# Loading the weights of a decoder step from two DMA queues: even pieces by SyncE, odd ones by ScalarE

## The chip, the cores and the metric

The kernel runs on all 8 cores of one Trainium2 chip. Every core runs the same program on its own rows, and every core reads all the weights. The metric is the device time in microseconds of the slowest core. The profile shows one execution on the slowest core.

## What is computed

One layer of a decoder step in fp32. Each core has 43 rows (33 prompt positions, 2 halo rows, 8 sample rows). In the reference, cut to what matters here:

```python
h = rmsnorm(x, g_mix_pre)
p = h @ w_in                                   # 2048 x 4352, then pooling, short conv, chunk gating
mix = jnp.concatenate([ya, yb, yc], axis=-1) @ w_out          # 2048 x 2048
x = x + rmsnorm(mix, g_mix_post)
a = rmsnorm(x, g_ffn_pre) @ up                 # 2048 x 11264
gate, val = jnp.split(a, 2, axis=-1)
gc, new = causal_conv(gate, prev, cw)
f = (jax.nn.gelu(gc + cb, approximate=True) * val) @ down     # 5632 x 2048
x = x + rmsnorm(f, g_ffn_post)
```

The weights are 47.7 million numbers, 191 MB in fp32, and each core reads them once.

## The kernel before

**Pieces.** All four weight matrices are cut on the host into 182 pieces of 128 partitions x 2048 numbers, 1 MiB each, in the order of use: pieces 0 to 33 are `w_in`, 34 to 49 `w_out`, 50 to 137 `w_up` (11 chunks of 8 pieces, four for the gate columns, then four for the value columns), 138 to 181 `w_down`. The last five (from `FINE` = 177) are loaded in 14 parts of half or quarter a piece.

**The way of a piece.** SyncE (SP) issues the DMA of piece p into slot p % 8 of the tile `raw` (line 311) after it has waited that `lo_done` has reached p - 7, which means that piece p - 8 has been split and its slot is free (line 310). The whole loading is SP's program, in order of p. ScalarE (ACT) waits for the landing, and for `piece_used`, and writes the rounded upper part, `w_hi` (4 slots, line 619). VectorE (DVE) subtracts it and writes the rest, `w_lo` (3 slots, line 856), which adds one to `lo_done`. TensorE (PE) waits for `lo_done` and multiplies both parts (lines 358 and 359). The split of the upper part is "hi(p)" below, that of the rest "lo(p)".

**What stands between the splits.** The programs of ACT and DVE are written out by hand: a call `split(first, last)` handles some pieces, and between calls stand the evictions of the accumulators, the norms (squares, roots, reciprocals), the gated convolution of each chunk (lines 1096 to 1115), the gelu (line 788) and the second splits of activations. Between `w_out` and `w_up` (pieces 50 to 60) stands the longest serial part: mean, root, `x1`, its turning and splitting. Loads are not part of ACT's program in this kernel. GpSimd (POOL) issues a few small stores and two loads of gains on its own queue.

**Layout in HBM.** Piece p is stored so that four interleaved groups of its 128 rows, 8 KB each, land on partitions in order (`interleaved`); this is the same for every piece.

Of the kernel before, what the change touches and what calls it, by code (L numbers as in the profile page):

```python
# [76 lines left out]
FINE = PIECES - 5  # L77
# [5 lines left out]
NB = ND + 1  # L83
RAW, HI, LO = 8, 4, 3
GROUP = 4


V_PRE, V_FFN, V_NORM = 0, KD, 2 * KD
# [16 lines left out]
def build():  # L105
# [32 lines left out]
    def weights(p):  # L138
        for src, first in ((w_down, P_DOWN), (w_up, P_UP), (w_out, P_OUT), (w_in, 0)):
            if p >= first:  # L140
                return src[p - first]

    def interleaved(p):

        return weights(p).rearrange("(j g) c -> g j c", j=GROUP)

# [18 lines left out]
    def sb(name, shape, where=None, plus=0, dt=F32):  # L165
        return nc.alloc_sbuf_tensor_at(name, shape, dt, offset=at[where or name] + 32 * -(-plus // 8))

    raw = sb("raw", [P, RAW, PIECE])
# [57 lines left out]
    with ExitStack() as ctx:  # L226
        def sem(name):
            return ctx.enter_context(nc.semaphore(name))
# [4 lines left out]
        landed = [sem(f"landed{i}") for i in range(RAW)]  # L233
        part_landed = [sem(f"part_landed{i}") for i in range(len(PARTS))]
        hi_done, lo_done, piece_used = sem("hi_done"), sem("lo_done"), sem("piece_used")
# [43 lines left out]
        def part_cols(part):  # L279

            a, n = PARTS[part]
            return slice(a * C, (a + n) * C)
# [22 lines left out]
        @block.sync  # L305
        def _(sp):
            def load(p):

                if p >= RAW:
                    sp.wait_ge(lo_done, p - RAW + 1)  # L310
                sp.dma_start(raw[:, p % RAW, :],
                             interleaved(p)).then_inc(landed[p % RAW], 16)

            sp.dma_start(xt[:, :, :].rearrange("p k t -> p (k t)"), x_t).then_inc(xt_in, 16)
            sp.dma_start(vecs[:, :], vecs_d).then_inc(vecs_in, 16)
            for p in range(2):
                load(p)
            sp.dma_start(xxt[:, :, :].rearrange("p k t -> p (k t)"), xx_t).then_inc(xxt_in, 16)
            load(2)
            sp.dma_start(consts[0:NX, 0:K_Z], consts_d[0:NX, 0:K_Z]).then_inc(consts_in, 16)  # L320
            sp.dma_start(consts[0:SR, K_Z:K_ALL], consts_d[0:SR, K_Z:K_ALL]).then_inc(consts_in, 16)
            for p in range(3, 9):
                load(p)

            sp.wait_ge(x_summed, 1)
            sp.dma_start(p_sb[NM:NM + PH, X0:X0 + POOL_W], pool_hist).then_inc(pool_hist_in, 16)
            sp.dma_start(ws[0:LOW, 0, :, :].rearrange("p h q -> p (h q)"), ws_d[0:LOW, :]).then_inc(ws_in, 16)
            sp.dma_start(ws[0:NX, 1, :, :].rearrange("p h q -> p (h q)"), ws_d[LOW:LOW + NX, :]).then_inc(ws_in, 16)
            sp.dma_start(bias_row[:, :], bias_d).then_inc(bias_in, 16)
            sp.dma_start(norm_rows[32:MR, :], sgu_norm.to_broadcast([MR - 32, SGU_W])).then_inc(norm_in, 16)  # L330
            for p in range(9, 20):
                load(p)

            sp.wait_ge(early_lo, 2)
            sp.dma_start(z_sb[NM:NM + CH, :], conv_hist).then_inc(conv_hist_in, 16)
            for p in range(20, FINE):
                load(p)
            for p in range(FINE, PIECES):
                sp.wait_ge(lo_done, p - RAW + 1)
                for part in PARTS_OF[p - FINE]:  # L340
                    o = part_cols(part)
                    sp.dma_start(raw[:, p % RAW, o],
                                 interleaved(p)[:, :, o]).then_inc(part_landed[part], 16)
            for n in range(ND):
                sp.wait_ge(y_done, n + 1)
                sp.dma_start(y_out[:, n * C:(n + 1) * C], f_sum[:, n * C:(n + 1) * C]).then_inc(y_stored, 16)
            sp.wait_ge(y_stored, 16 * ND)
            sp.wait_ge(stored, 16 * 3)
            sp.wait_ge(xa_stored, 16 * 3)
# [3 lines left out]
        def _(pe):  # L353
# [14 lines left out]
            def in_piece(p):  # L368
                i = min(p // KQ, IN_CHUNKS)
                cols = in_cols(i)[1]  # L370
                kts = PIECE // cols
                k0 = (p - KQ * i) * kts

                if p == 0:
                    pe.wait_ge(early_lo, 1)
                if p == in_end(0) + 1:
                    pe.wait_ge(early_lo, 2)
                if i in V_PARTS and k0 == 0:
                    pe.wait_ge(x_copied, i)
                if k0 == 0 and i >= 2:  # L380
                    pe.wait_ge(p_done, i - 1)
                pe.wait_ge(lo_done, p + 1)
                for kt in range(kts):
                    k = k0 + kt
                    first, last = k == 0, k == KD - 1
                    ins = halves(acc[i % 2][0:SM, 0:cols], cols, a1[:, k, :], p, kt, cols, first, last)
                    if i in V_PARTS:

                        at_col, _, w = V_PARTS[i]
                        bank = acc[2 + i - V0 // C][0:NX, 0:w]  # L390
                        lo0 = kt * cols + at_col
                        hi, lo = w_hi[:, p % HI, lo0:lo0 + w], w_lo[:, p % LO, lo0:lo0 + w]
                        pe.matmul(bank, ax_hi[:, k, :], hi, start=first, stop=False)  # L393
                        pe.matmul(bank, ax_hi[:, k, :], lo, start=False, stop=False)  # L394
                        ins = pe.matmul(bank, ax_lo[:, k, :], hi, start=False, stop=last)  # L395
                ins.then_inc(piece_used, 1)
# [214 lines left out]
        def _(act):  # L611
            def split(first, last):

                for p in range(first, last + 1):
                    act.wait_ge(landed[p % RAW], 16 * (p // RAW + 1))

                    if p >= HI:
                        act.wait_ge(piece_used, p - HI + 1)
                    act.activation(w_hi[:, p % HI, :], raw[:, p % RAW, :], ACT.Copy).then_inc(hi_done, 1)  # L619

            def root(m, n, rows, count):
                act.wait_ge(mean_done, count)
                act.activation(small[0:rows, m + n:m + 2 * n], small[0:rows, m:m + n],
                               ACT.Sqrt).then_inc(root_done, 1)
# [13 lines left out]
            act.wait_ge(gained, 1)  # L638
            act.activation(a1[:, :, 0:NM], xg[:, :, :], ACT.Copy).then_inc(early_hi, 1)
            split(0, 1)  # L640
            root(M_X, 1, SM, 1)
            act.wait_ge(xxt_in, 16)
            act.activation(sq_x[:, :, :], xxt[:, :, :], ACT.Square).then_inc(x_squared, 1)
            split(2, 2)
            act.wait_ge(gained, 2)
            act.activation(ax_hi[:, :, :], xxt[:, :, :], ACT.Copy).then_inc(early_hi, 1)

            def in_low(i):

                cols = in_cols(i)[1]  # L650
                act.wait_ge(piece_used, in_end(i) + 1)
                if i == 0:
                    act.wait_ge(factor_done, 1)
                if i >= 2:
                    act.wait_ge(p_done, i - 1)
                act.activation(half[0:NM, i % 2, 0:cols], acc[i % 2][LOW:SM, 0:cols], ACT.Copy,
                               scale=small[LOW:SM, M_X + 3:M_X + 4]).then_inc(low_out, 1)
                if i in V_PARTS:

                    _, v0, w = V_PARTS[i]  # L660
                    act.wait_ge(factor_done, 2)
                    act.activation(vx[0:NX, v0:v0 + w], acc[2 + i - V0 // C][0:NX, 0:w], ACT.Copy,
                                   scale=small[0:NX, M_XX + 3:M_XX + 4]).then_inc(vx_done, 1)
# [9 lines left out]
            for n in range(ND):  # L673
                split(n + 3, n + 3)
                x_rows(n)
# [711 lines left out]
```

## Time and profile before

| | |
|---|---|
| median of 3 runs | 593.87 us (593.05 to 595.43) |
| the profiled execution, its own time | 591.22 us |
| its span on the slowest core | 589.6 us (cores from 587.5 to 589.6) |
| DVE / PE / ACT busy | 83% / 77% / 69% of the span |
| bytes moved by DMA | 193.87 MB, mean 329 GB/s |

How to read it: the span runs from the first to the last instruction of the slowest core; the execution's own time is 1.6 us more. A busy share is an average over the span. The mean share of the 16 DMA engines and the rate in GB/s are given for slices of the span. The chain is followed back from the last instruction, at each step to what released it.

### The profile page before, as it was taken

Reading aid. Unit: us, or ns where it says so; the run is one execution under the profiler, and the core shown is the slowest. Engines: PE = TensorE matmul, PEld = TensorE weight load, DVE = VectorE, ACT = ScalarE, POOL = GpSimd, SP = SyncE. Lnnn points to the kernel's source line nnn. Section 1 sums busy time; section 2 is a strip of 40 time slices with the busy share of each in tenths; the row PEclk is TensorE's granted clock in tenths of the full one; section 3 lists DMA queues with packets and bytes.
Section 4 is the critical chain, followed back from the end, with each engine's and each line's share of the span. In section 5 each row is a group of like instructions: output and inputs, shape, how many; then the busy total and the mean of one; then the engine's idle time right before and its main releaser. Section 6 shows DMA issues by size and latency. Waiting matters only on the chain.

```text
span 589.6 us, 6739 instructions; the slowest of 8 cores (587.5 to 589.6 us)
## 1 busy us (share of the span) xinstructions
PE 456.8 (77%) x2012; PEld 328.4 (56%) x2012; DVE 487.7 (83%) x465; ACT 404.6 (69%) x320; POOL 11.0 (2%) x28
## 2 busy tenths in 40 slices
PE   4699989888875977878769787697776976776674
PEld 4577758665543655655546555465554644444563
DVE  2776698999789999998888888889888778786886
ACT  4765785866796778667666667666675776666764
POOL 2010000100000000000000000000000000000000
PEclk9999987989896989989888898989989899999997
DMA  8999999999999999999999999999999999999991
GB/s 236 336 336 342 339 345 333 341 336 346 345 337 334 338 341 345 338 337 340 342 342 346 342 336 341 348 335 347 340 338 337 341 337 345 347 335 337 340 277 53
DMA packets 28999, 193.87 MB, mean 329 GB/s; under 512 B 3576, under 2 KB 3849, under 8 KB 6308
## 3 DMA queue, kind: packets, MB, share of 16 engines
q1 hardware_dynamic: 28660, 193.24, 96.7%
q8 instruction: 17, 0.28, 0.3%
q0 software_dynamic: 304, 0.21, 0.1%
q14 instruction: 18, 0.15, 0.1%
HBM read 192.85 MB, written 0.58 MB: 328 GB/s over the span
## 4 chain that ended last, share of the span: by engine, by line
DMA 52%; PE 16%; DVE 14%; ACT 8%; issue 8%; SPq 1%; DVEq 0%; ACTq 0%
DMA raw<-w_up 22%; DMA raw<-w_down 17%; DVE w_lo L856 10%; DMA raw<-w_out 9%; ACT w_hi L619 7%; PE acc L358 5%; PE acc L359 5%; DMA raw<-w_in 3%; PE acc L395 1%; PE acc L393 1%; PE acc L394 1%; DVE gate_y L1110 1%; PE tp L358 1%; ACT junk L737 1%; DVE gate_y L1108 0%
## 5 line engine op out<-in xcount | busy, mean ns | idle before, releaser
L856 DVE TENSOR_TENSOR w_lo<-raw,w_hi 128x2048 fp32r<-128x2048 f32 x177 | 401.6, 2289 | 78.8 <-ACT w_hi L619 55.8
L619 ACT ACTIVATE w_hi<-raw 128x2048 fp32r<-128x2048 f32 x177 | 336.4, 1911 | 127.6 <-DMA raw<-w_up 48.3
L358 PE MATMUL acc<-w_hi,mix 128*112 128x512 f32 x416 | 179.8, 432 | 59.6 <-DVE w_lo L856 58.5
L359 PE MATMUL acc<-w_lo,mix 128*112 128x512 f32 x416 | 173.4, 417 | 0.0
L358 PEld LDWEIGHTS acc<-w_hi,mix 128*112 128x112 f32 x416 | 78.3, 188 | 106.8 <-issue 84.9
L358 PE MATMUL acc<-w_hi,h_st 128*112 128x512 f32 (+1 forms) x176 | 65.9, 384 | 34.3 <-DVE w_lo L856 34.3
L359 PEld LDWEIGHTS acc<-w_lo,mix 128*112 128x112 f32 x416 | 78.7, 189 | 21.8
L358 PE MATMUL acc<-w_hi,a 128*122 128x512 f32 (+1 forms) x144 | 60.6, 423 | 11.2 <-DVE w_lo L856 11.1
L359 PE MATMUL acc<-w_lo,h_st 128*112 128x512 f32 (+1 forms) x176 | 63.4, 370 | 0.0
L358 PEld LDWEIGHTS acc<-w_hi,h_st 128*112 128x112 f32 x176 | 31.2, 177 | 54.5 <-issue 48.4
L359 PE MATMUL acc<-w_lo,a 128*122 128x512 f32 (+1 forms) x144 | 59.1, 413 | 0.0
L358 PEld LDWEIGHTS acc<-w_hi,a 128*122 128x122 f32 x144 | 29.5, 205 | 20.6 <-issue 14.4
L359 PEld LDWEIGHTS acc<-w_lo,h_st 128*112 128x112 f32 x176 | 31.3, 178 | 6.0
L359 PEld LDWEIGHTS acc<-w_lo,a 128*122 128x122 f32 x144 | 29.6, 206 | 5.4
L773 ACT ACTIVATE gate_sb<-acc,small 112x512 f32<-112x512 f32 x11 | 7.5, 686 | 19.0 <-PE acc L359 16.8
L1110 DVE SCALAR_TENSOR_TENSOR gate_y<-tp,vecs_sb,gate_y 128x43 f32<-128x43 f32 x88 | 17.0, 256 | 2.3
L632 ACT ACTIVATE w_hi<-raw 128x512 fp32r<-128x512 f32 (+1 forms) x14 | 11.3, 814 | 4.7 <-DMA raw<-w_down 4.5
L865 DVE TENSOR_TENSOR w_lo<-raw,w_hi 128x512 fp32r<-128x512 f32 (+1 forms) x14 | 12.4, 918 | 1.7 <-ACT w_hi L632 1.6
L365 PE MATMUL tp<-ones,sq_m 128*122 128x1 f32 x32 | 6.7, 345 | 8.7 <-ACT sq_m L637 8.7
L358 PE MATMUL tp<-w_hi,h_st 128*112 128x256 f32 x44 | 11.7, 298 | 1.8 <-DVE w_lo L865 1.7
L548 PEld LDWEIGHTS tp<-consts_sb,val_sb 112*128 112x128 f32 x88 | 11.5, 191 | 1.1
L539 PEld LDWEIGHTS tp<-consts_sb,gate_sb 112*128 112x128 f32 x88 | 11.5, 191 | 1.1
(146 smaller groups left out, 281.4 us busy)
## 6 DMA issues: line engine op xcount, KB each, us to landing
raw<-w_up SPq DMA_DIRECT2D x88, 1024.0 KB, 19.3
raw<-w_down SPq DMA_DIRECT2D x39, 1024.0 KB, 20.1
raw<-w_in SPq DMA_DIRECT2D x34, 1024.0 KB, 16.2
raw<-w_out SPq DMA_DIRECT2D x16, 1024.0 KB, 18.3
raw<-w_down SPq DMA_DIRECT2D x6, 512.0 KB, 19.6
raw<-w_down SPq DMA_DIRECT2D x8, 256.0 KB, 17.6
xxt<-xx_t SPq DMA_DIRECT2D x1, 640.0 KB, 13.7
xt<-x_t SPq DMA_DIRECT2D x1, 464.0 KB, 4.3
```

The source lines that it names most:

```text
L358: pe.matmul(bank, lhs, hi, start=first, stop=False)
L359: return pe.matmul(bank, lhs, lo, start=False, stop=last)
L365: ins = pe.matmul(tp[0][0:SM, 0:1], sq_m[:, k, :], ones[:, 0:1], start=k == 0, stop=k == KD - 1)
L393: pe.matmul(bank, ax_hi[:, k, :], hi, start=first, stop=False)
L539: ins = pe.matmul(tp[c % 2][:, j * NZ:(j + 1) * NZ], gate_sb[0:SR, c % 2, j * P:(j + 1) * P], consts[0:SR, K_Z:K_Z + NZ], start=True, stop ...
L548: ins = pe.matmul(tp[2 + c % 2][:, j * NR:(j + 1) * NR], val_sb[0:SR, c % 2, j * P:(j + 1) * P], consts[0:SR, K_SUM:K_SUM + NR], start=Tru ...
L619: act.activation(w_hi[:, p % HI, :], raw[:, p % RAW, :], ACT.Copy).then_inc(hi_done, 1)
L632: act.activation(w_hi[:, p % HI, o], raw[:, p % RAW, o], ACT.Copy).then_inc(hi_done, 1)
L773: act.activation(gate_sb[0:SR, c % 2, :], acc[up_bank(c, 0)][0:SR, :], ACT.Copy, scale=small[0:SR, S_R2:S_R2 + 1]).then_inc(gate_out, 1)
L856: dve.tensor_tensor(w_lo[:, p % LO, :], raw[:, p % RAW, :], w_hi[:, p % HI, :].bitcast(F32), ALU.subtract).then_inc(lo_done, 1)
L865: dve.tensor_tensor(w_lo[:, p % LO, o], raw[:, p % RAW, o], w_hi[:, p % HI, o].bitcast(F32), ALU.subtract).then_inc(lo_done, 1)
L1110: ins = dve.scalar_tensor_tensor(out=y, in0=zi, scalar=wi, in1=y, op0=ALU.mult, op1=ALU.add)
```

## The change

From piece 20 to piece 176 SP issues only the even pieces, each with the wait it had. After hi(p), ACT looks at q = p + 6: if q is odd, above 20 and below 177, ACT waits that `lo_done` has reached q - 7 (which is p - 1: the rest of piece p - 2 is written), and issues the DMA of piece q on its own queue. These are the 78 pieces 21, 23, ... 175; SP keeps 79 even ones (20 to 176), the first 20 and the 14 parts of the last five. A slot of `raw` is always filled by the same issuer from piece 20 on, since 8 is even.

```diff
+TWO_FROM, ACT_AHEAD = 20, 6
...
-            for p in range(20, FINE):
+            for p in range(TWO_FROM, FINE, 2):
                 load(p)
...
                     act.activation(w_hi[:, p % HI, :], raw[:, p % RAW, :], ACT.Copy).then_inc(hi_done, 1)
+                    q = p + ACT_AHEAD
+                    if TWO_FROM < q < FINE and q % 2 == 1:
+
+                        act.wait_ge(lo_done, q - RAW + 1)
+                        act.dma_start(raw[:, q % RAW, :], interleaved(q)).then_inc(landed[q % RAW], 16)
```

## Rows read from the trace of the kernel before

**Rows 1.** The page: its first line.

```profile
span 589.6 us, 6739 instructions; the slowest of 8 cores (587.5 to 589.6 us)
```

**Rows 2.** The page: DMA share and rate in 40 slices, packets, and the main queue.

```profile
DMA  8999999999999999999999999999999999999991
GB/s 236 336 336 342 339 345 333 341 336 346 345 337 334 338 341 345 338 337 340 342 342 346 342 336 341 348 335 347 340 338 337 341 337 345 347 335 337 340 277 53
DMA packets 28999, 193.87 MB, mean 329 GB/s; under 512 B 3576, under 2 KB 3849, under 8 KB 6308
...
q1 hardware_dynamic: 28660, 193.24, 96.7%
```

**Rows 3.** Busy time of the engines by stretch, with DMA share and rate last.

```profile
core 7: us, PE busy (x) PEld busy (x) DVE busy (x) ACT busy (x) POOL busy (x), PEclk, DMA share, GB/s
...
50.00:100.00 50.00, 47.13 (x218) 36.58 (x217) 39.39 (x35) 33.13 (x28) 0.52 (x1) 0.90 1.00 338
...
150.00:205.00 55.00, 40.69 (x151) 26.25 (x151) 48.88 (x50) 43.77 (x49) 0.49 (x1) 0.88 1.00 339
...
300.00:440.00 140.00, 108.48 (x451) 77.21 (x450) 121.15 (x141) 95.48 (x69) 0.00 (x0) 0.91 1.00 341
440.00:550.00 110.00, 80.12 (x311) 50.93 (x309) 87.51 (x57) 74.72 (x52) 0.58 (x1) 0.98 1.00 340
550.00:589.60 39.60, 24.32 (x176) 21.40 (x176) 30.14 (x36) 22.57 (x29) 0.00 (x0) 0.92 0.66 210
```

**Rows 4.** The page: the chain that ended last, by engine.

```profile
DMA 52%; PE 16%; DVE 14%; ACT 8%; issue 8%; SPq 1%; DVEq 0%; ACTq 0%
```

**Rows 5.** The chain in order of time, around 473 us: start, duration, what.

```profile
473.50 19.37 DMA raw<-w_down
493.01 1.92 ACT w_hi L619
495.09 2.30 DVE w_lo L856
```

**Rows 6.** All waits: SP's longest.

```profile
SPq L310 <- DVE w_lo L856: 427.5, 168, 9.4
```

**Rows 7.** The tile raw: durations in ns (min/median/max), who waited, time to landing.

```profile
L619 ACT ACTIVATE w_hi<-raw x177: 1891/1913/1923, 11.6 to 561.4; 128x2048 fp32r<-128x2048 f32 x177
L856 DVE TENSOR_TENSOR w_lo<-raw,w_hi x177: 2273/2292/2294, 13.6 to 563.5; 128x2048 fp32r<-128x2048 f32 x177
L311 SPq DMA_DIRECT2D raw<-w_up x88: 534/535/536, 152.8 to 420.1; - x88
...
L342 SPq DMA_DIRECT2D raw<-w_down x14: 534/755/3678, 543.8 to 563.7; - x14
...
  ACT w_hi L619: 109.8, 107
...
DMA to landing us min/median/max: 9.5/19.5/28.0
```

**Rows 8.** DMA issues: queue, size, median us from issue to landing.

```profile
raw<-w_in SPq DMA_DIRECT2D x34, 1024.0 KB, 16.2
...
ffn<-tail POOLq DMA_DIRECT2D x1, 88.0 KB, 6.3
...
pool_p<-p_sb POOLq DMA_DIRECT2D x1, 30.0 KB, 6.0
```

**Rows 9.** ACT in order of time, between w_out and w_up.

```profile
181.88 3.71 ACT L619 ACTIVATE w_hi<-raw 128x2048 fp32r<-128x2048 f32 x2
...
192.82 3.70 ACT L619 ACTIVATE w_hi<-raw 128x2048 fp32r<-128x2048 f32 x2
```

**Rows 10.** DVE in order of time, the same stretch.

```profile
177.47 2.28 DVE L856 TENSOR_TENSOR w_lo<-raw,w_hi 128x2048 fp32r<-128x2048 f32 x1
...
187.43 2.28 DVE L856 TENSOR_TENSOR w_lo<-raw,w_hi 128x2048 fp32r<-128x2048 f32 x1
...
191.29 2.29 DVE L856 TENSOR_TENSOR w_lo<-raw,w_hi 128x2048 fp32r<-128x2048 f32 x1
```

## The prediction

> **What bounds the kernel now.** I read the slices first, then the stretches, the chain, and last the waits of the three engines that a piece passes. The reader is to see in the slices that the DMA engines are busy from the second slice to the 38th, at 333 to 348 GB/s [rows 2], and in the stretches that this share is 1.00 whatever the compute engines do: 338 GB/s while PE is busiest, 339 in the serial part between `w_out` and `w_up`, 341 and 340 in the long stages [rows 3]. The main queue alone fills 96.7% of 16 engines' span [rows 2]. So the transfers never pause, and their rate, not their start, sets the time: a piece of 1.049 MB at 341 GB/s takes 3.08 us, against 1.91 us for hi and 2.29 us for lo [rows 7]. The chain says the same in another form: over half of it is DMA [rows 4], and where it runs steadily it goes round one slot of `raw`: 19.4 us of transfer, 1.9 of hi, 2.3 of lo, 24.0 us until the next transfer of that slot starts [rows 5]. Eight slots in 24.0 us are 3.0 us a piece, the same rate. It would be wrong to read the 19.4 us as a latency that a second queue could cut: with the engines at 1.00 it is mostly a queue of some 19.5 / 3.08 = 6.3 pieces.
>
> **SP's side, removed.** 78 issues of 0.535 us [rows 7] are 41.7 us off SP's queue. SP waits 427.5 us for free slots [rows 6] and issues as soon as one is free, so nothing of this was on the path: gain 0. The remaining even loads, the 14 parts and the stores of y stand in the same order behind each other; an even load has no odd one ahead of it, which was issued before it was free anyway. POOL's stores have a queue of their own and are not passed.
>
> **ACT's side, added.** 78 waits and 78 issues. No DMA issue of ACT is in this trace. The nearest row is SP's for the same transfer, 0.535 us, the same to 2 ns in the 88 loads of `w_up`; the other end is 3.68 us, the longest issue in the tail, where SP issues 14 part loads within 20 us [rows 7]. I take 0.535: ACT's queue would hold at most three or four pieces at a time, fewer than SP's eight slots in steady work that never lengthened an issue. That is 41.7 us of ACT's queue. ACT idles 109.8 us in 107 waits for landings [rows 7], about one wait for each piece in the long stages; in 300 to 440 us it is busy 95.5 of 140 us, and 23 odd issues add 12.3 us, leaving 32 [rows 3]. In the densest stretch, 150 to 205 us, it is busy 43.8 of 55 and gets 9 issues, 4.8 us [rows 3]. So ACT stays under the DMA's pace; on the path 0. With the tail's median, 0.755, it would be 59 us and still hidden. With 3.68 us each, ACT would need 1.91 + 1.84 = 3.75 us a piece, more than 3.08: some 155 pieces x 0.67 = 104 us worse, near 698. The 88 issues of `w_up`, made with up to eight pieces outstanding and never over 0.536, leave that end a hundredth, which stands in the last tenths that the range may leave out.
>
> **The added wait.** After hi(p), p odd, ACT waits for lo(p - 2). Steadily, lo(p - 2) has ended before hi(p) starts (lo of a piece ends 4.5 us after its landing [rows 5], two pieces are 6.2 us apart), so the wait is empty. Where DVE has a convolution to do it may come one lo late, 2.29 us at most [rows 7]. Behind the wait stand hi(p + 1) and the evictions; for hi(p + 1) DVE has no use until lo(p) is done, and PE waits for lo. Cost 0, upper end 2.29 us once per chunk, itself hidden while transfers are queued.
>
> **The loads leave later.** An odd piece left at the end of lo(q - 8); now it leaves after hi(q - 6). Steadily: hi(p) to hi(p + 6) is six pieces, 18.4 us; less 1.9 of hi it leaves 16.5 us for the transfer, against the 19.4 of the row: 5.4 pieces in flight for odd loads, 6.3 for even ones, on average about half a piece fewer. The worst place is the serial part. In order of p, the splits of these rows are hi(52) and hi(53) at 181.88, hi(55) as the second at 192.82 [rows 9], and lo(51), lo(52) and lo(53) [rows 10]. lo(51) ends at 179.75 and lo(52) only at 189.7, so before, SP issued piece 59 at 179.8 and nothing for ten us, three pieces' time, and the share stayed 1.00 [rows 3]. After, 59 leaves when hi(53) ends, 185.6 [rows 9], 5.8 us later. At 181 us pieces 54 to 59 are outstanding or due; without 59 there are five, of which 1.5 are moved by 185.6; then 59 joins, and 60 at 189.7 as before, with about three in flight. 61 leaves after hi(55), at 194.7 instead of 193.6 [rows 9, 10]. The engines don't run dry: cost 0, upper end 5.8 us if they did.
>
> **Two rings share the engines.** POOL's stores of 30 and 88 KB landed in 6.0 and 6.3 us while pieces on SP's queue needed 16 to 20 [rows 8]: another queue is not served behind SP's but beside it. So a piece at the head of each queue moves at half rate, and the two tend to land closer together, with up to one piece's time (3.1 us) between the order of use and the order of landing. Slots cover that. It can cost once, at the end, 0 to 3.1 us; since the last five pieces all come on SP's queue behind 176, and 175 leaves some three pieces earlier, I take 0.
>
> **Sum.** SP's issues 0, ACT's issues 0, the added wait 0, the later loads 0, the two rings 0, against the profiled execution: 591.2 us (span 589.6 [rows 1] and 1.6 around it). The runs' median is 2.65 us above that execution, so I predict **594.0 us** for the changed kernel's median. What remains unknown is the rate of the mixture, for which no row exists. From 60 to 550 us one per cent of rate is 4.9 us. The slices bound it: 333 (-2.3%, +11.8 us) and 348 (+2.1%, -9.9 us) against 341 [rows 2, 3]. These are short swings of a single queue, so both ends are far for a lasting change; I take no change, since in every stretch, with few and many slots free, the rate is 338 to 341 [rows 3].
>
> **Rivals.**
> - *The rate rises a little.* An engine's waits for memory are partly filled by the other queue's packets; half the way to the best slice, 1%, gives 589 us. For it: single slices reach 348 [rows 2], so neither the engines nor memory stop at 341. Against: the share is already 1.00, with no pause between packets to fill, and all eight cores end within 2.1 us of each other [rows 1], as if one limit held them. Chance 0.20.
> - *The rate rises to a ceiling above this one.* With the best slice's 348 GB/s throughout, 584 us. For and against as above, only that a lasting 2% is farther. Chance 0.07. The Trainium skill, HBM Reference, section Access, puts each core's share at about 358 GB/s when both cores of a pair stream; by that figure, as an estimate, the 490 us at 341 would become 467 and the kernel 571 us. No row here reaches 358.
> - *The rate falls.* Every engine then alternates between rows of two pieces 1 MiB or more apart, in the whole stretch where both queues run. If HBM serves that worse, a loss of 1.2% is 6 us, 600 us; the worst slice's rate gives 606. It decides from 0.6%, under 339 GB/s on average, as it has no slack to eat. For it: slices under 337 do occur with the engines full, so memory can be slower than the engine. Against: before, up to six pieces stood in the queue, and the rate was the same in every stretch. Chance 0.20.
> - *ACT holds the loads back.* Its program order delays odd pieces at each eviction or root; if in the serial part and around the chunks the odd pieces come too late, ACT waits for one while even ones lie ready in slots. Place: 180 to 210 us; it decides when under about one piece is in flight. Price 5.8 us there, 600 us, and 603 with 3.1 at the end. Against: three in flight at the worst point. Chance 0.05.
> - *It changes nothing because it does not do what it says*: ACT's transfers go in the same ring as SP's. Same time; held in the forecast.
>
> **How the numbers follow.** About 0.5% (3 us) is what a measurement of this kernel can tell from no change. No change within that: 0.48. Faster 0.20 + 0.07 = 0.27. Slower 0.20 + 0.05 = 0.25. The range takes in both slice bounds, 584 to 605, and leaves out some of the ceiling case, the worst of the falling rate and of ACT's issues; the forecast's own range is 591 to 597.
>
> **What would show it.** Right: a second hardware queue with some 82 MB beside SP's 111 MB; DMA share 1.00 and 338 to 341 GB/s in the same stretches; ACT's issues at 0.54 us, with its waits for landings down from 109.8 us by up to 42; SP's wait for slots longer, since it issues half. Transfers near 16 us for odd and 20 for even pieces. Wrong: long stretches whose rates are 2 GB/s or more off these; a share below 1.00 near 185 us; ACT's issues longer than a microsecond; PE's or DVE's idle time growing for lo that waits on an odd piece while the next even one has landed.

## The result, and the profile after

The changed kernel takes 596.49 us (median of 9 runs, 594.68 to 597.63), the kernel before 593.74 us in the same comparison: ratio 1.0043, 95% interval 1.0030 to 1.0055. It is slower, by a little less than the 0.5% that the prediction called its bound, and 2.5 us above the predicted 594.0.

The page of the changed kernel: span, slices, queues, and the lines that tell the two queues' transfers apart:

```profile
span 595.7 us, 6739 instructions; the slowest of 8 cores (592.0 to 595.7 us)
...
DMA  8999999999999899999999999999999999999991
GB/s 223 337 338 332 341 329 341 335 336 344 338 339 336 272 319 345 340 345 338 338 332 341 339 341 339 335 340 340 339 342 341 335 328 344 343 344 341 334 301 55
...
q1 hardware_dynamic: 17428, 111.45, 55.8%
q10 hardware_dynamic: 11232, 81.79, 40.6%
...
raw<-w_out SPq DMA_DIRECT2D x8, 1024.0 KB, 20.5
raw<-w_out ACTq DMA_DIRECT2D x8, 1024.0 KB, 15.4
```

The change did what it says: 81.8 MB go by a second hardware queue. Against [rows 2], the reader is to see one place: slice 14 (194 to 209 us) is at 272 GB/s and slice 15 at 319. Before, no slice between the second and the 38th was under 333, and after, all the others in that stretch are at 328 or more. In the transfers' times there is a difference that the mean hides: an odd `w_out` piece, issued by ACT, lands 15.4 us after its issue, an even one 20.5.

The same by stretch, the kernel before first, then the changed one (columns as in [rows 3]):

```profile
20.00:180.00 160.00, 137.07 (x625) 99.73 (x623) 132.18 (x95) 114.19 (x90) 6.61 (x11) 0.95 1.00 340
...
190.00:200.00 10.00, 9.77 (x41) 6.87 (x41) 9.28 (x12) 7.73 (x10) 0.00 (x0) 0.97 1.00 342
200.00:210.00 10.00, 8.97 (x43) 6.49 (x42) 9.22 (x13) 8.79 (x6) 0.00 (x0) 1.00 1.00 338
210.00:230.00 20.00, 16.13 (x71) 11.74 (x70) 18.33 (x15) 15.00 (x13) 0.00 (x0) 0.91 1.00 340
230.00:550.00 320.00, 243.96 (x998) 167.90 (x996) 271.11 (x269) 219.29 (x155) 0.58 (x1) 0.95 1.00 341
```

```profile
20.00:180.00 160.00, 140.58 (x615) 102.43 (x614) 125.79 (x89) 109.13 (x83) 7.68 (x11) 0.90 1.00 338
...
190.00:200.00 10.00, 8.48 (x34) 6.46 (x35) 8.86 (x18) 8.41 (x15) 0.49 (x1) 0.59 0.79 275
200.00:210.00 10.00, 9.55 (x41) 6.50 (x40) 9.28 (x9) 7.82 (x7) 0.00 (x0) 1.00 0.98 296
210.00:230.00 20.00, 16.05 (x71) 11.91 (x70) 18.17 (x23) 15.14 (x12) 0.00 (x0) 0.91 0.99 329
230.00:550.00 320.00, 248.80 (x1008) 172.89 (x1007) 271.55 (x271) 220.69 (x157) 0.58 (x1) 0.93 1.00 339
```

Worked out from these rates: from 190 to 210 us, 67 and 42 GB/s less for ten us each are 3.2 us of transfer; 210 to 230 is another 0.6; the long stretches, 2 GB/s less each, are 0.9 and 1.9. The sum, 6.6 us, is near the 6.1 us between the two spans. But only 2.75 us of those 6.1 are the change, by the medians; the profiled execution of the kernel before lay 2.65 us under its median, and the changed kernel's 0.7 over its own. The dip alone is about as large as the change. It is there on the other cores too: over 190 to 230 us the mean of all eight loses 2.7 us of transfer. The 2 GB/s are within what single executions differ by. In the run below that has only the last three odd pieces on ACT, nearly all of this stretch comes by one queue, and its slowest core shows the same 339:

```profile
230.00:550.00 320.00, 245.76 (x988) 170.57 (x987) 265.56 (x266) 215.69 (x153) 0.58 (x1) 0.92 1.00 339
```

Why the dip is there, ACT shows (start, duration, what; in brackets the idle time before and what ended it). First hi(49) of the kernel before, then the changed kernel:

```profile
168.57 1.91 ACT L619 ACTIVATE w_hi<-raw 128x2048 fp32r<-128x2048 f32 x1 [0.54 <-DMA raw<-w_out]
```

```profile
173.11 1.92 ACT L620 ACTIVATE w_hi<-raw 128x2048 fp32r<-128x2048 f32 x1 [0.55 <-DMA raw<-w_out]
174.29 0.54 ACTq L625 DMA_DIRECT2D raw<-w_up  x1
...
175.55 1.90 ACT L620 ACTIVATE w_hi<-raw 128x2048 fp32r<-128x2048 f32 x1
...
189.22 1.91 ACT L620 ACTIVATE w_hi<-raw 128x2048 fp32r<-128x2048 f32 x1
189.43 0.54 ACTq L625 DMA_DIRECT2D raw<-w_up  x1
```

In the changed kernel these are hi(48) at 173.1, just landed, hi(49) at 175.6 without a wait, and hi(52) at 189.2, which was at 181.9 before [rows 9]. Piece 48, an even one, landed at 173.0 us and 165.2 before, 7.8 us late; piece 49 was only 2 us late and had to wait for it. On the mean of the eight cores lo(49) ended 5.9 us late, while the bytes moved by then were behind by about 1 us only (both worked out from the transfers' landings and ends in the trace). The serial part between `w_out` and `w_up` then began 7 us late, with `w_up` pieces already in the slots. It gives back no slot for its ten us, and this time the transfers in flight did not last: at 201 us two pieces were outstanding on this core, where five were before.

### The profile page after: what moved, and what is told of

It reads as the page before. It is cut to its first block, busy times and chain, and to the rows that moved or that the text cites. A ratio compares the mean times of both kernels' runs of the same rounds, so it can differ in the third digit from the quotient of the medians.

```text
span 595.7 us, 6739 instructions; the slowest of 8 cores (592.0 to 595.7 us)
## 1 busy us (share of the span) xinstructions
PE 468.0 (79%) x2012; PEld 337.7 (57%) x2012; DVE 486.6 (82%) x465; ACT 404.8 (68%) x320; POOL 12.1 (2%) x28
## 4 chain that ended last, share of the span: by engine, by line
DMA 56%; PE 17%; DVE 12%; issue 7%; ACT 6%; ACTq 1%; SPq 1%; DVEq 0%
DMA raw<-w_up 30%; DMA raw<-w_down 17%; DVE w_lo L862 8%; DMA raw<-w_out 7%; PE acc L359 6%; ACT w_hi L620 5%; PE acc L360 5%; DMA raw<-w_in 3%; PE acc L394 1%; PE acc L395 1%; PE acc L396 1%; ACTq L625 1%; DVE gate_y L1116 1%; PE tp L359 1%; PE tp L451 0%
## 5 line engine op out<-in xcount | busy, mean ns | idle before, releaser
L359 PE MATMUL acc<-w_hi,mix 128*112 128x512 f32 x416 | 181.8, 437 | 60.9 <-DVE w_lo L862 58.9
L360 PE MATMUL acc<-w_lo,mix 128*112 128x512 f32 x416 | 175.2, 421 | 0.0
L359 PEld LDWEIGHTS acc<-w_hi,mix 128*112 128x112 f32 x416 | 79.5, 191 | 108.3 <-issue 85.8
L359 PE MATMUL acc<-w_hi,h_st 128*112 128x512 f32 (+1 forms) x176 | 69.4, 404 | 28.6 <-DVE w_lo L862 28.0
L360 PE MATMUL acc<-w_lo,h_st 128*112 128x512 f32 (+1 forms) x176 | 67.2, 392 | 0.0
L359 PEld LDWEIGHTS acc<-w_hi,h_st 128*112 128x112 f32 x176 | 33.3, 189 | 47.8 <-issue 40.2
L359 PEld LDWEIGHTS acc<-w_hi,a 128*122 128x122 f32 x144 | 30.3, 211 | 21.3 <-issue 15.4
L360 PEld LDWEIGHTS acc<-w_lo,h_st 128*112 128x112 f32 x176 | 33.4, 190 | 7.4
L359 PE MATMUL tp<-w_hi,h_st 128*112 128x256 f32 x44 | 11.5, 294 | 1.1 <-DVE w_lo L871 1.1
L549 PEld LDWEIGHTS tp<-consts_sb,val_sb 112*128 112x128 f32 x88 | 11.5, 191 | 1.1
L540 PEld LDWEIGHTS tp<-consts_sb,gate_sb 112*128 112x128 f32 x88 | 11.5, 191 | 1.1
## 6 DMA issues: line engine op xcount, KB each, us to landing
raw<-w_up SPq DMA_DIRECT2D x44, 1024.0 KB, 19.1
raw<-w_up ACTq DMA_DIRECT2D x44, 1024.0 KB, 18.2
raw<-w_out SPq DMA_DIRECT2D x8, 1024.0 KB, 20.5
raw<-w_out ACTq DMA_DIRECT2D x8, 1024.0 KB, 15.4
```

The lines of the kernel that those rows point to most:

```text
L359: pe.matmul(bank, lhs, hi, start=first, stop=False)
L360: return pe.matmul(bank, lhs, lo, start=False, stop=last)
L540: ins = pe.matmul(tp[c % 2][:, j * NZ:(j + 1) * NZ], gate_sb[0:SR, c % 2, j * P:(j + 1) * P], consts[0:SR, K_Z:K_Z + NZ], start=True, stop ...
L549: ins = pe.matmul(tp[2 + c % 2][:, j * NR:(j + 1) * NR], val_sb[0:SR, c % 2, j * P:(j + 1) * P], consts[0:SR, K_SUM:K_SUM + NR], start=Tru ...
```

## The experiments

Three theories stood at the start. **A, order:** the new queue is empty when it starts, so its first piece overtakes some of those that wait in SP's queue, and pieces needed first land late. **B, rate:** two queues mixed move fewer bytes a second. **C, late issue:** ACT issues odd pieces too late around the serial part. **D**, added later: each issue or wait on ACT costs something. Every ratio is against the kernel before on the same chip.

**Where the two queues begin and end.** The start at 50, and an end at 50:

```diff
-TWO_FROM, ACT_AHEAD = 20, 6
+TWO_FROM, ACT_AHEAD = 50, 6
...
+            for p in range(20, TWO_FROM):
+                load(p)
             for p in range(TWO_FROM, FINE, 2):
                 load(p)
```

> Two queues only from piece 50 on (63 odd pieces on ACT). Theory A (order): in the changed kernel piece 21 overtook 18 to 20, from there on the even pieces landed 2 to 4 us after the odd ones that follow them, so that lo(49) ended some 6 us late and the serial part met full slots; the loss lies before piece 50. A expects lo(49) as in the kernel before (172 to 174 us), no slice under 330 GB/s around 200 us, and the time within 0.2% of before. Rival B (the rate of two queues mixed is lower): 63/78 of the loss stays, ratio about 1.003. Rival C (ACT issues late in the serial part): the dip at 195 to 205 us stays, ratio about 1.004.

Measured: 1.0069 (1.0057 to 1.0082). A's first form, that the loss lies before piece 50, is wrong, and so is the forecast of no dip. But C is not the only one left: the trace shows that piece 51, issued at 155.6 us, landed at 166.8, before 48 and 49 (167.4 and 173.9), which had been issued 8 to 11 us earlier. The overtaking had moved with the switch, and now hit the last pieces of `w_out` directly.

```diff
-TWO_FROM, ACT_AHEAD = 20, 6
+TWO_FROM, TWO_TO, ACT_AHEAD = 20, 50, 6
...
-            for p in range(TWO_FROM, FINE, 2):
+            for p in range(TWO_FROM, TWO_TO, 2):
+                load(p)
+            for p in range(TWO_TO, FINE):
                 load(p)
...
-                    if TWO_FROM < q < FINE and q % 2 == 1:
+                    if TWO_FROM < q < TWO_TO and q % 2 == 1:
```

> Two queues only for pieces 20 to 49 (15 odd ones on ACT), from piece 50 on all loads by SP, as before. Theory A (order) expects the whole loss: lo(49) near 178 us, the dip near 200 us at under 330 GB/s, ratio 1.003 to 1.006. Rival B (mixed rate) expects a fifth of it, ratio 1.001. Rival C (late issue in the serial part) expects no dip there and ratio 1.000, since 59 is issued by SP as soon as lo(51) is done.

Measured: 1.0023 (1.0012 to 1.0034). Between the theories' numbers; its cores tell more than its time. Busy times from 200 to 210 us, cores 1, 2, 3, 6 and 7 in this order:

```profile
200.00:210.00 10.00, 8.85 (x38) 5.80 (x36) 9.39 (x7) 6.82 (x5) 0.00 (x0) 1.00 0.93 297
...
200.00:210.00 10.00, 8.98 (x43) 6.50 (x42) 9.28 (x13) 8.81 (x6) 0.00 (x0) 1.00 1.00 353
...
200.00:210.00 10.00, 8.69 (x36) 5.66 (x35) 9.38 (x6) 7.67 (x5) 0.00 (x0) 1.00 0.99 283
...
200.00:210.00 10.00, 8.97 (x43) 6.51 (x42) 9.27 (x10) 8.82 (x7) 0.00 (x0) 1.00 1.01 358
...
200.00:210.00 10.00, 9.23 (x41) 6.51 (x40) 9.38 (x6) 8.47 (x6) 0.00 (x0) 1.00 0.96 301
```

On cores 1, 3 and 7 the even pieces from 30 to 48 landed 3 to 4 us after the odd ones that follow them, lo(49) ended at 177 to 179 us, and the dip is there, with one queue alone running in it: C is out as its cause. On cores 2 and 6 even and odd landed in turn, lo(49) ended at 173 to 174, and there is no dip; their 353 and 358 GB/s, above the 341 of the steady stretches, come while the neighbouring core (3 and 7) is the one that dips. The other three lie between (lo(49) at 175 to 176 us, 320 to 359 GB/s). The same program falls either way, core by core; the spans are 591.6, 589.2 and 590.7 us against 586.9 and 588.2.

**Late issue alone, one queue.**

```diff
             for p in range(20, FINE):
+                if p % 2 == 1:
+                    sp.wait_ge(hi_done, p - 5)
                 load(p)
```

> Everything on SP's queue in order, but each odd piece q from 21 to 175 is issued only after hi(q - 6), as late as ACT issues it in the changed kernel; the even one behind it waits too. Theory A (order) expects no loss, lo(49) at 172 to 174 us, ratio under 1.001, as the order of landing stays that of use. Rival C (late issue) expects the dip and a ratio of 1.004 or more, since even pieces are held as well. Rival B expects 1.000.

Measured: 1.0005 (0.9996 to 1.0014). From 180 to 210 us its slowest core:

```profile
180.00:190.00 10.00, 6.35 (x27) 4.95 (x28) 9.07 (x22) 8.12 (x16) 0.49 (x1) 0.55 1.01 339
190.00:200.00 10.00, 9.57 (x40) 6.33 (x39) 9.43 (x10) 7.82 (x8) 0.00 (x0) 1.00 1.01 351
200.00:210.00 10.00, 8.92 (x41) 6.31 (x40) 9.16 (x16) 8.82 (x7) 0.00 (x0) 1.00 1.00 341
```

C has fallen. Here an odd piece waits for the end of hi(q - 6), which is later than ACT issues it in the changed kernel (there mostly while hi(q - 6) runs or before it), the even ones are held behind them, and there is no dip.

**Two queues from the start of the kernel.**

```diff
-            for p in range(3, 9):
+            for p in (4, 6, 8):
                 load(p)
...
+            for q in (1, 3, 5, 7):
+                act.dma_start(raw[:, q % RAW, :], interleaved(q)).then_inc(landed[q % RAW], 16)
             act.wait_ge(xt_in, 16)
```

with SP's other loops, and ACT's condition, over even and odd pieces from 8 on.

> Two queues from the first piece: SP issues the even pieces, ACT 1, 3, 5 and 7 at its start and the odd ones from 9 on after hi(q - 6). Both queues start empty, so no piece overtakes a backlog. Theory A (order) expects even and odd to land in turn (even first), lo(49) within 2 us of before, hardly a dip, and a ratio of at most 1.002, though the first pieces share the rate and land up to 3 us later. Rival B (mixed rate) expects at least the changed kernel's 1.0043. Rival C expects the dip near 200 us and 1.004.

Measured: 1.0103 (1.0090 to 1.0117), a miss for A as put: the queues were not level at the start. SP had `x_t` and the vectors to load first, and ACT's four pieces went in at 1.1 us:

```profile
1.07 3.10 ACTq L641 DMA_DIRECT2D raw<-w_in  x4
...
18.78 3.71 ACT L619 ACTIVATE w_hi<-raw 128x2048 fp32r<-128x2048 f32 x2 [4.48 <-DMA raw<-w_in]
```

hi(0) began at 18.8 us on this core, and at 11.6 in the kernel before (the L619 line of [rows 7]), as 1, 3, 5 and 7 had the engines beside it. It is overtaking again, at the most serial place of all, and that reading came after the run.

**Three pieces alone.** ACT's condition and SP's loop go by a list; everything else stays on SP:

```diff
-TWO_FROM, ACT_AHEAD = 20, 6
+ACT_AHEAD = 6
+ON_ACT = (51, 53, 55)
...
-            for p in range(TWO_FROM, FINE, 2):
-                load(p)
+            for p in range(20, FINE):
+                if p not in ON_ACT:
+                    load(p)
...
-                    if TWO_FROM < q < FINE and q % 2 == 1:
+                    if q in ON_ACT:
```

> Only pieces 51, 53 and 55 are issued by ACT (after hi(45), hi(47), hi(49)), all others by SP. Theory A in its second form: a piece on the empty queue overtakes the pieces that wait in SP's queue; overtaking costs time where it delays 46 to 49, the last of w_out, on which the serial part waits. A expects 49 to land near 174 us instead of 168, lo(49) near 178, under 330 GB/s between 190 and 210 us, and nearly the whole loss of the start at 50: ratio 1.004 to 1.007 from 3 pieces. Rival B (mixed rate) and a rival D (a cost for each issue or wait on ACT) expect 3/63 of that loss: 1.000.

Measured: 1.0056 (1.0044 to 1.0068), from 3 pieces of 177. Transfers issued from 140 to 165 us on its slowest core, two of the three by ACT, then its rates, then ACT:

```profile
raw<-w_out SPq DMA_DIRECT2D x4, 1024.0 KB, 21.4
raw<-w_up SPq DMA_DIRECT2D x3, 1024.0 KB, 24.4
raw<-w_up ACTq DMA_DIRECT2D x2, 1024.0 KB, 11.5
```

```profile
190.00:200.00 10.00, 9.64 (x39) 7.26 (x38) 9.07 (x20) 8.65 (x16) 0.00 (x0) 0.64 0.82 272
200.00:210.00 10.00, 8.96 (x37) 5.89 (x37) 9.39 (x6) 7.86 (x6) 0.00 (x0) 1.00 0.96 280
```

```profile
162.68 1.91 ACT L622 ACTIVATE w_hi<-raw 128x2048 fp32r<-128x2048 f32 x1 [1.76 <-PE acc L362]
162.75 0.54 ACTq L627 DMA_DIRECT2D raw<-w_up  x1
...
168.84 1.91 ACT L622 ACTIVATE w_hi<-raw 128x2048 fp32r<-128x2048 f32 x1 [3.28 <-DMA raw<-w_out]
...
174.19 1.91 ACT L622 ACTIVATE w_hi<-raw 128x2048 fp32r<-128x2048 f32 x1 [2.83 <-DMA raw<-w_out]
```

Pieces on the empty queue needed 11.5 us, those in SP's queue 21.4 and 24.4. hi(48) and hi(49), the second and third split in the last fence, waited 3.3 and 2.8 us for their landings, and hi(49) began at 174.2 us. The dip follows, as deep as in the changed kernel. When piece 51 was issued, five pieces were outstanding on SP's queue on every core, and it landed before three of them. B and D, which expected 1.000, can't explain it. What no run shows is the same order of landing made on one queue; so order is shown together with the second queue that causes it, and not by itself.

**The start at 60**, after the serial part (the first diff with `TWO_FROM` 60):

> Two queues from piece 60 on: 58 odd pieces on ACT, the first (61) issued after hi(55), when the serial part is over. Theory A expects lo(49) as before (172 to 174 us), overtaking that delays only pieces that have 3 to 5 us in their buffers, and a ratio of 1.000 (0.9985 to 1.0015). Rivals B and D expect 58/63 of the loss of the start at 50, 1.006.

Measured: 1.0047 (1.0035 to 1.0059). A miss for A's second form: hi(49) on time, hardly a dip (316 GB/s from 190 to 200 us on the slowest core, 309 on its neighbour, none on the other six), and yet 2.7 us lost. From piece 60 on even pieces landed 1 to 3 us after the odd ones that follow them, to the end, on every core (20.2 us from issue to landing against 15.1 from 250 to 500 us on the slowest). The last landing came no later than before, to within 0.2 us on the mean of the cores, but the end 2.5 us later: the time between the two was 10.6 us before, within 0.2 on every core, and is 12.9 here. So there is a second place.

**The sides swapped**, ACT even, SP odd:

```diff
-TWO_FROM, ACT_AHEAD = 20, 6
+TWO_FROM, ACT_AHEAD = 19, 6
...
-            for p in range(TWO_FROM, FINE, 2):
+            for p in range(TWO_FROM + 2, FINE, 2):
...
-                    if TWO_FROM < q < FINE and q % 2 == 1:
+                    if TWO_FROM < q < FINE and q % 2 == 0:
```

> The changed kernel with the sides swapped from piece 20: ACT issues the even pieces (20 to 176), SP the odd ones. Theory A: the queue that holds the backlog at the start lands late, now the odd one, to which 49, the last piece before the serial part, belongs, so lo(49) is a further 2 to 4 us late: 180 to 184 us, ratio at least that of the changed kernel, 1.005 to 1.010. Rivals B and D see no difference between the sides: 1.004.

Measured: 1.0068 (1.0054 to 1.0081). The side did change: the odd pieces from 31 to 49, now SP's, landed 6 to 9 us after the even ones before them, instead of 3. The ratio is in A's range, but lo(49) ended at 175 to 179 us, not 180 to 184. The changed kernel was not run on this chip and its interval touches this one, so the ratio tells nothing apart.

**A gap around the serial part:** `ON_ACT = (*range(21, 34, 2), *range(61, FINE, 2))`, 65 pieces.

> Two queues for pieces 20 to 34 and from 60 on; 35 to 59 all on SP's queue: 65 of the 78 pieces stay on ACT. Theory A expects the order to be right again by piece 42, lo(49) at 172 to 175 us, no dip near 200 us, and a ratio of 1.000 (up to 1.0015). Rivals B and D expect 65/78 of the changed kernel's loss, 1.0036.

Measured: 1.0046 (1.0033 to 1.0059). Missed like the start at 60, which has the same end: six of eight cores had lo(49) at 173 us and no dip. On cores 2 and 3 lo(49) ended at 177 and 178 us for another reason: the order was right again, but their granted clock was 0.77 and 0.81 from 110 to 180 us, where the other six had 0.95 to 0.98, and their splits were late long before (lo(24) ended at 106 and 110 us, at 102 before the change). By 180 us core 2 had moved 60.0 MB and core 3 58.1 (59.4 before the change), and from 190 to 200 us core 2 dips while core 3 does not:

```profile
190.00:200.00 10.00, 9.72 (x34) 7.27 (x33) 9.07 (x17) 8.27 (x17) 0.00 (x0) 0.63 0.82 268
...
190.00:200.00 10.00, 9.68 (x36) 7.33 (x36) 9.06 (x19) 8.52 (x16) 0.00 (x0) 0.63 0.98 369
```

This fits the account above: a serial part that starts late leads to a dip where the bytes are on time, and not where they are as late as the splits. It is one core each, and they are neighbours, so it is no more than a hint.

**The end.** `ON_ACT = (171, 173, 175)`, the last three odd pieces alone:

> Only pieces 171, 173 and 175 are issued by ACT. They overtake 167 to 170, 172 and 174 on SP's queue. Theory A expects the last landing unchanged, 170 landed 4 to 8 us late, and 1.5 to 3 us more between the last landing and the end: ratio 1.0025 to 1.005 from 3 pieces. Rivals B and D expect 1.000.

Measured: 1.0037 (1.0023 to 1.0051), again from 3 pieces. Transfers issued from 520 to 550 us, and ACT at the end of its slowest core, then ACT of the kernel before:

```profile
raw<-w_down SPq DMA_DIRECT2D x5, 1024.0 KB, 26.3
raw<-w_down ACTq DMA_DIRECT2D x3, 1024.0 KB, 11.4
```

```profile
548.14 1.91 ACT L622 ACTIVATE w_hi<-raw 128x2048 fp32r<-128x2048 f32 x1 [3.50 <-DMA raw<-w_down]
...
563.60 5.50 ACT L622 ACTIVATE w_hi<-raw 128x2048 fp32r<-128x2048 f32 x3
...
577.80 4.27 ACT L640 ACTIVATE w_hi<-raw 128x512 fp32r<-128x512 f32 x8
586.07 0.38 ACT L738 ACTIVATE half<-tp 48x256 f32<-48x256 f32 x1 [4.01 <-PE tp L362]
```

```profile
561.40 1.91 ACT L619 ACTIVATE w_hi<-raw 128x2048 fp32r<-128x2048 f32 x1 [1.27 <-DMA raw<-w_down]
...
574.66 5.16 ACT L632 ACTIVATE w_hi<-raw 128x512 fp32r<-128x512 f32 x8 [0.80 <-DMA raw<-w_down]
581.61 0.38 ACT L730 ACTIVATE half<-tp 48x256 f32<-48x256 f32 x1 [1.79 <-PE tp L359]
```

hi(176) is the last of the three splits at 563.6, so about 567.2 us, against 561.4 before. The last parts are split back to back and end at 582.1 us, 2.2 us after the 579.8 of before, and then the eviction waits 4.0 us for PE instead of 1.8: splits and matmuls that should have been done before the last landing are done after it. The two make the 4.5 us between the last evictions. That compares the run's worst core with an execution that lay 2.6 us under this chip's median for the kernel before. On the mean of its eight cores the time from the last landing to the end is 12.3 us, 1.7 more than the 10.6 of before, and this chip's medians differ by 2.0 us.

**Neither place.** `ON_ACT = tuple(range(61, 150, 2))`, 45 pieces:

> Two queues only for pieces 60 to 150: 45 odd pieces (61 to 149) on ACT, everything else on SP. Theory A in its third form: overtaking costs in two places alone, before the serial part (46 to 49 late) and at the end (the last whole pieces late, so that TensorE still works off a backlog after the last landing, 2.4 us in the run from piece 60). A expects neither here: ratio 1.000, at most 1.0015. Rivals B (rate) and D (cost on ACT) expect 45/58 of the loss of the start at 60: 1.0036.

Measured: 1.0003 (0.9988 to 1.0019). From 60 to 150 the two queues and 45 issues on ACT cost nothing that can be told (the medians, 594.72 and 593.86 us, are 0.9 us apart, inside the interval). Yet the order was disturbed, as these transfers issued from 250 to 500 us show:

```profile
raw<-w_up ACTq DMA_DIRECT2D x29, 1024.0 KB, 15.9
raw<-w_up SPq DMA_DIRECT2D x28, 1024.0 KB, 20.2
```

The start at 60, which differs from this run by the end alone, had 1.0047. The first stretch added, `ON_ACT = (*range(21, 34, 2), *range(61, 150, 2))`, 52 pieces:

> Two queues for pieces 20 to 34 and 60 to 150: 52 odd pieces on ACT. Theory A expects at most 1.002 (the end is right again; 20 to 34 may cost up to 0.7 us, as in the run with the gap alone). Rivals B and D expect 52/78 of the changed kernel's loss, 1.003 to 1.004.

Measured: 1.0021 (1.0013 to 1.0030), a hair over A's bound, and under B's and D's 1.003 to 1.004. Pieces 20 to 34 may cost 0.5 us (by the medians of the two runs) to 1 us (by their ratios), or nothing, as the two intervals overlap. The two profiles do not put it at these pieces: the mean bytes moved by 100, 190 and 500 us are the same in both, to 0.1 MB, which is 0.3 us. What it is stays open.

**The changed kernel again**, for the measure of that chip:

> The changed kernel once more, on the chip of these runs, as the measure for the others. All theories: its ratio of 1.003 to 1.006, lo(49) near 178 us and the dip near 200 us. Theory A alone says beforehand where it lies: 2 to 3 us between 190 and 215 us, the rest before and after.

Measured: 1.0045 (1.0028 to 1.0062). Its slowest core had 289 and 299 GB/s from 190 to 210 us, against 342 and 338 before: 2.7 us, as A had said beforehand. lo(49) ended at 177 to 179 us.

## Why the prediction was right, and where it failed

**Right: what binds, and what binds least.** The transfers set the time, and 45 issues taken from SP and given to ACT moved it by nothing that can be told. SP's wait for slots grew as forecast, from 427.5 to 481.9 us. The range held: 584 to 605 us around 594.0, and 596.5 was measured; the forecast of no change within 0.5% met 0.43%. But the sum behind it was five zeros, and one of them, the two rings, was not zero. That the number came out close is partly luck: the loss happens to be small, and the same kind of overtaking cost 1.03% in the start from the first piece.

**The step that failed: "Two rings share the engines".** It saw that a queue is served beside another and not behind it, and allowed up to 3.1 us between the order of use and the order of landing. Its size was near: in the changed kernel the even pieces of 30 to 48 landed 1.3 to 3.9 us after the odd ones that follow them, on seven of eight cores (3.1 us ahead of them before), and piece 21 passed just one of the pieces outstanding on SP's queue. Where the old queue holds more it was too small: in the runs that switch at 51 or 171, the first piece passed three of five (11.5 us against 24.4). What was wrong is the next sentence, that slots cover it and that it can cost only at the end. The time is not only a matter of bytes: at the serial part the order decides how late it starts, while the bytes go on filling slots. The dip that follows costs 2.7 to 3.8 us by the rates from 190 to 210 us on the slowest cores of three runs. At the end, 0 was taken out of 0 to 3.1. The changed kernel itself paid little there, 0.4 us on the mean of its cores, as after the dry spell at 200 us even pieces landed before odd ones again on all eight cores, which they did on none in the start at 60, where no such spell came. But the last three pieces alone cost 0.37%, 2.2 us.

**"The loads leave later": right, with the wrong check.** Late issue costs nothing (1.0005). It counted three pieces in flight at the worst point, which held for the order of before; with hi(52) at 189.2 instead of 181.9 they ran out. One of its readings is off by its own rule: hi(55), the second split of the merged row at 192.82, ends at 196.5, so piece 61 would leave then and not at 194.7.

**"ACT's side, added".** The issue took 0.542 us, near the 0.535 taken. Its cover was not even needed: issues run while a split runs (162.75 in the split from 162.68, three pieces on ACT). Some start even before the split behind which they stand in the program: 174.29 in the changed kernel is piece 55's, inside hi(48), and it stands behind hi(49). So ACT's wait for landings stayed at 107.3 us [rows 7: 109.8], where up to 42 less had been expected.

```profile
L625 ACTq DMA_DIRECT2D raw<-w_up x44: 542/542/543, 160.9 to 428.6; - x44
...
  ACT w_hi L620: 107.3, 93
```

**"The loads leave later" in numbers.** 16.5 us for odd and some 20 for even pieces were expected; 15.4 and 20.5 were measured in `w_out`, 18.2 and 19.1 at the median of `w_up`. The 16.5 are six pieces, 18.4 us, less the 1.9 of hi; as the issue does not wait for the end of that split, nothing was to be taken off, and 18.4 is close to the 18.2 of `w_up`. The 15.4 and 20.5 of `w_out` are the queues' order.

**The signs of being wrong.** Of those that the prediction named, two came near its letter. The long stretches are 2 GB/s off (338 and 339 for 340 and 341), which, after the run of the last three pieces, is more likely the execution than the queues. A share below 1.00 came at 190 to 200 us (0.79), and at 180 to 190 it was full. The last sign looked for an odd piece that comes late while the next even one has landed; it was the even ones that came late.

**The rivals.** Those of the rate did not come: 45 pieces of two queues without a loss bound it (1.0019 at most), and no stretch of the changed kernel's slowest core shows a rise toward the best slices, or toward the 358 GB/s of the Trainium skill, HBM Reference, section Specifications (TRN2) (the prediction names the section behind it). Ten us at 353 to 369 GB/s do occur, on cores whose neighbour dips. "ACT holds the loads back", at 0.05, had the dip, near its place (180 to 210 us), twice the price (5.8 us against 2.75), and the wrong mechanism: not ACT's program order but the order on the engines. It deserved more, because its test was a row that was there: a serial part that gives back no slot for ten us.

## What to carry to other kernels

A second queue is no second lane for the same stream: a transfer on it passes some of those that wait in the first, here one of three or four where little waited and three of five where more did. In the steady stretches of this kernel, where bytes set the time and the buffers cover the disorder, that cost nothing that could be told. It cost time where computing waits for the last of a group and then holds the buffers, and at the end. Before such a change, mark these places, count the backlog of the old queue at the moment of the switch, and test with three transfers at each place. A whole-kernel ratio of 1.004 hid a harmless stretch and a costly place, and a second costly place showed only when the queues were switched elsewhere.

## What the runs showed that was not expected

- Which of the two queues leads stays for long: in the changed kernel's profile even pieces were behind odd ones in `w_out` on seven of eight cores, and with the end at 50 on six; the two where they were not have two of the three shortest spans of that run.
- Three reordered transfers of 1 MiB each can cost 3.3 us of 591, no less than all 78 (2.7 of 594).
- A DMA that ACT issues behind an activation mostly starts 0.07 us after that activation's start (the median of the 78), and 25 of the 78 started before it, as soon as their own wait was over.
- When one core falls dry, its neighbour moves more: 268 and 369 GB/s on cores 2 and 3 with the gap, 256 and 360 on cores 4 and 5 with the sides swapped, 301 and 358 on cores 7 and 6 with the end at 50. So the 341 GB/s of the steady stretches is not the most that one core's engines move here.
